# V copied by ScalarE, an earlier edge merge and x2 store, and another order of group 0 in the first stage of a hybrid decoder layer

## The edit

Six edits, all of them to the order of work or to the engine that does it; what is computed stays.

- The copy of V from its bank (`v_out`) goes from VectorE to ScalarE, where it stands between the decays.
- Pool copies the edge of group g to group g + 1 at the start of group g, as soon as the decays of group g exist; before it did so at the start of group g + 1.
- SyncE issues the store of the fourth residual ahead of the load of `u4` for channel block 3, and the store of the first `x2st` half ahead of `load_h(i0 + 6)`.
- VectorE computes the fourth residual before `head_out(g, 1)` and `head_sums(g, 3)`.
- In group 0 TensorE turns x tiles 4 and 5 before the third "ca" chunk.
- In group 0 VectorE has another order of state steps, "ca" gates, turned x tiles and heads.

```diff
@@ sync @@
             load_h(i0 + 4)
             load_h(i0 + 5)
+            store_h(i0 + 3)
             load_u4(g, 3)
-            store_h(i0 + 3)
+            if g < 3:
+                store_x2(g - 1, 0)
             load_h(i0 + 6)
             if g < 3:
-                store_x2(g - 1, 0)
                 store_x2(g - 1, 1)
@@ pool @@
         for g in range(NG):
             i0 = 4 * g - 4
+            if g < 3:
+                e.wait_ge(*W("edge", g, 3))
+                e.tensor_copy(out=elm[:, g + 1, :, 0:1], in_=elm[:, g, :, 4:5]).then_inc(*N("elm0", g + 1))
             if g:
-                e.wait_ge(*W("edge", g - 1, 3))
-                e.tensor_copy(out=elm[:, g, :, 0:1], in_=elm[:, g - 1, :, 4:5]).then_inc(*N("elm0", g))
                 rstd(1, i0, W("ss1", i0))
@@ pe @@
         for c in range(4):
             updates(0, c)
+        transposes(4, "xT", "xnT")
+        transposes(5, "xT", "xnT")
         in_chunk(0, "ca", 2)
         in_chunk(0, "ca", 3)
-        for i in range(4, 8):
-            transposes(i, "xT", "xnT")
+        transposes(6, "xT", "xnT")
+        transposes(7, "xT", "xnT")
@@ act @@
+        def v_out(g, s):
+            e.wait_ge(*W("in_ps", g, "v", s))
+            if g:
+                e.wait_ge(*W("o_ps", g - 1, 3))
+            a(V[:, s, :], B.at(("v", g, s))[:], AF.Copy).then_inc(*N("v", g, s))
...
-            for h in H4:
-                decays(g, h)
+            v_out(g, 0)
+            v_out(g, 1)
+            decays(g, 0)
+            v_out(g, 2)
+            decays(g, 1)
+            v_out(g, 3)
+            decays(g, 2)
+            decays(g, 3)
@@ dve @@
-        def v_out(g, s):
-            e.wait_ge(*W("in_ps", g, "v", s))
-            if g:
-                e.wait_ge(*W("o_ps", g - 1, 3))
-            e.tensor_copy(out=V[:, s, :], in_=B.at(("v", g, s))[:]).then_inc(*N("v", g, s))
...
             log_sums(g, 0)
-            v_out(g, 0)
             log_sums(g, 1)
-            v_out(g, 1)
             qk_head(g, 0)
             log_sums(g, 2)
-            v_out(g, 2)
             qk_head(g, 1)
             log_sums(g, 3)
             if g:
                 z_scaled(g - 1, 0)
-            v_out(g, 3)
...
                 state_step(0, 0)
+                state_step(0, 1)
+                x_turned(4)
+                state_step(0, 2)
                 conv_in(0, 2)
-                state_step(0, 1)
-                conv_in(0, 3)
-                state_step(0, 2)
-                x_turned(4)
                 state_step(0, 3)
                 x_turned(5)
+                conv_in(0, 3)
+                x_turned(6)
+                x_turned(7)
                 head_sums(0, 0)
                 head_sums(0, 1)
-                x_turned(6)
                 head_out(0, 0)
                 head_sums(0, 2)
-                x_turned(7)
                 head_out(0, 1)
...
             x2_turned(i0)
+            residual(i0 + 3)
             head_out(g, 1)
             head_sums(g, 3)
-            residual(i0 + 3)
             head_out(g, 2)
```

## The program it belongs to

```python
proj = rmsnorm(h, norm_mix) @ w_in            # 1024 -> 3072: q, f, v, og, ca, cg (512 each)
forget = lb + (1 - lb) * sigmoid(fg)
o, s_new = hgrn2_scan(silu(q), 1 - forget, v, log(forget), s0)   # 4 heads, 128x128 state
#   b = cumsum(log f); scores = mask(q exp(b) . k exp(-b)); o = scores @ v + (q exp(b)) @ s
o_a = rmsnorm(o, hgrn_out_norm) * silu(og)
u = ca * sigmoid(cg)                          # causal depthwise convolution, width 31
z = conv(u) + bias
o_b = silu(layernorm(z))
h = h + concat(o_a, o_b) @ w_out
xn2 = rmsnorm(h)
h = h + (silu(xn2 @ w_gate) * (xn2 @ w_up)) @ w_down             # 1024 -> 2816 -> 1024
h = h + sigmoid(rmsnorm(h) @ w_ple_gate) * (p @ w_ple_proj)
y = rmsnorm(h)
```

## The kernel as it stood

| | before |
|---|---|
| time, median of 3 | 1006.65 us (1006.5 to 1006.82) |
| the profiled execution's own time | 1006.92 us |
| its span, slowest core | 1005.4 us (cores 1002.2 to 1005.4) |
| mean granted TensorE clock | 0.967 and 0.970 on the two dies |
| PE busy over the span | 911.4 us (91%) |
| DVE, ACT, POOL busy | 450.7, 380.5, 172.5 us |
| 0 to 440 us: PE, DVE, ACT, POOL busy | 363.9, 233.0, 228.2, 93.8 us |

### Profiler output for the unedited kernel

How to read it: one execution, slowest core, us unless ns; L and a number is a source line. 1 busy time by engine, 2 the same in 40 slices (tenths; PEclk the granted TensorE clock), 3 DMA queues, 4 the chain that set the end, 5 groups by cost and what they waited for, 6 DMA issues and landing times.

```text
span 1005.4 us, 16551 instructions; the slowest of 8 cores (1002.2 to 1005.4 us)
## 1 busy us (share of the span) xinstructions
PE 911.4 (91%) x5547; PEld 464.8 (46%) x5547; DVE 450.7 (45%) x669; ACT 380.5 (38%) x632; POOL 172.5 (17%) x294
## 2 busy tenths in 40 slices
PE   3986969895988899999899999999999999999994
PEld 2443425342444454444357464554654444444442
DVE  3345376455644665569931221211222444444444
ACT  2563673556354644542242111111212333333333
POOL 5312210310031113121302000000000221122111
PEclk9997999988898999999899999999999999999999
DMA  9943535610372746496117985050241212231211
GB/s 181 161 122 93 83 66 160 183 64 11 96 201 43 151 152 176 147 172 174 46 53 103 173 124 84 1 85 1 36 90 52 90 59 75 89 90 58 77 57 53
DMA packets 69530, 98.78 MB, mean 98 GB/s; under 512 B 4091, under 2 KB 52923, under 8 KB 69433
## 3 DMA queue, kind: packets, MB, share of 16 engines
q1 hardware_dynamic: 40009, 68.33, 23.1%
q0 software_dynamic: 29440, 29.40, 21.1%
HBM read 100.83 MB, written 27.13 MB: 127 GB/s over the span
## 4 chain that ended last, share of the span: by engine, by line
PE 73%; DVE 10%; issue 7%; ACT 4%; DMA 3%; POOL 1%; SPq 1%; DVEq 0%; ACTq 0%; POOLq 0%
PE pg L827 29%; PE pg L1091 16%; PE pg L687 9%; PE pg L1116 6%; PE pg L800 5%; DVE L L1611 2%; PE pg L719 2%; PE pg L1124 1%; DMA h1s<-hst 1%; DMA x2s<-x2st 1%; DMA xst<-xp 1%; DVE V L1712 1%; DVE ctmp L1855 1%; PE pt L669 1%; PE pt L1105 1%
## 5 line engine op out<-in xcount | busy, mean ns | idle before, releaser
L827 PE MATMUL pg<-xn2T,slot 128*128 128x512 bf16 (+1 forms) x1600 | 291.4, 344 | 0.0
L827 PEld LDWEIGHTS pg<-xn2T,slot 128*128 128x128 bf16 x1600 | 156.0, 98 | 131.7 <-issue 7.7
L1091 PE MATMUL pg<-wdn,hid 128*128 128x512 bf16 (+1 forms) x748 | 166.6, 380 | 0.0
L1841 DVE TENSOR_TENSOR hid<-hid,pg 128x512 bf16<-128x512 bf16 (+1 forms) x110 | 65.3, 594 | 208.6 <-PE pg L827 203.4
L1143 ACT ACTIVATE hid<-pg 128x512 bf16<-128x512 f32 (+1 forms) x110 | 57.3, 521 | 235.5 <-PE pg L827 235.5
L1091 PEld LDWEIGHTS pg<-wdn,hid 128*128 128x128 bf16 (+1 forms) x748 | 73.0, 99 | 84.3 <-issue 0.4
L687 PE MATMUL pg<-xnT_odd,win 128*128 128x512 bf16 x256 | 64.2, 407 | 9.7 <-DVE V L1712 4.8
L687 PE MATMUL pg<-xnT_even,win 128*128 128x512 bf16 x256 | 65.1, 414 | 6.3 <-DVE V L1712 3.0
L1116 PE MATMUL pg<-wpgs,xn3T 128*128 128x512 bf16 (+1 forms) x272 | 64.3, 379 | 3.0 <-DVE xn3T L1991 3.0
L1984 DVE TENSOR_TENSOR hd<-hd,pg 128x512 f32<-128x512 f32 (+1 forms) x34 | 23.4, 687 | 82.1 <-PE pg L1091 77.1
L490 POOL TENSOR_SCALAR ss<-ss 128x1 f32<-128x1 f32 (+1 forms) x68 | 13.6, 200 | 251.9 <-ACT junk L1143 197.7
(11 more groups left out here) (224 smaller groups left out, 1131.1 us busy)
## 6 DMA issues: line engine op xcount, KB each, us to landing
u<-uds SPq DMA_DIRECT2D x64, 135.0 KB, 3.2
hst<-xp SPq DMA_DIRECT2D x16, 512.0 KB, 4.9
h1s<-hst SPq DMA_DIRECT2D x16, 512.0 KB, 4.4
hd<-h1s SPq DMA_DIRECT2D x16, 512.0 KB, 4.1
yp<-yb SPq DMA_DIRECT2D x16, 512.0 KB, 2.9
xst<-xp SPq DMA_DIRECT2D x11, 512.0 KB, 8.1
win<-w_in POOLq DMA_DIRECT2D x5, 1024.0 KB, 23.5
slot<-wg POOLq DMA_DIRECT2D x5, 1024.0 KB, 13.2
```

The source lines that it names most:

```text
L827: ins = e.matmul(bk[:, :cn], lhsT=w[:, k, 128 * n:128 * n + 128], rhs=xn2T[min(col, 3)][:, k, c0 - 512 * min(col, 3):c0 - 512 * min(col, 3 ...
L1091: ins = e.matmul(bk[:r, :], lhsT=hid[:, k, tok(i)], rhs=wd[:, k, 512 * half:512 * half + 512], start=(k == 0), stop=(k == 21))
L1841: e.tensor_tensor(out=h_, in0=h_, in1=B.at(("ff", k_, 1))[:, :cn], op=ALU.mult).then_inc(*N("hid", k_))
```

## On the chip

New time over old: 0.9645, so faster.

The changed kernel is faster: the ratio to the kernel before is 0.9645, with a 95% interval of 0.9617 to 0.9672. On 1006.65 us that is 35.7 us, or about 971 us (single executions of 971.59 and 970.15 us; the median of all its executions, 983.76 us, holds two in which cores of one die ran at a lower clock, and the ratio leaves those out).

The account below looks back on a forecast made before the run. The first 400 us were taken as bound by a chain between TensorE, VectorE and ScalarE. Terms 5 + 2 + 8 + 6 + 4 + 2 = 27 us, taken as 24, gave 983 us, range 974 to 994 us.

Parts of the forecast that it names:

- what TensorE waits for is lost: First 400 us: TensorE's waits in the chain with VectorE and ScalarE are lost time; feed-forward stages behind should only shift.
- 2 us for group 0, as weights and x still have to arrive: Group 0: turning x tiles 4 to 7 before the head work gains 2 us, as weights and x must still arrive.
- 6 us for the x2 store: Groups 1 and 2: moving the x2 store ahead removes most of the 8.1 us x2st waits, 6 us.
- 4 us for the earlier fourth residual: The earlier fourth residual frees a bank for the convolution, gaining 4 of 5.7 us of waits.
- 8 us for V on ScalarE: Four groups: V copies leave VectorE, ScalarE takes them nearly free between decays, banks come free earlier; 8 us.
- 5 us for the early edge in group 2 and 2 us in group 1: Early edge copy ends VectorE's idling before the gains: 5 of 10 us in group 2, 2 us in group 1.
- Some of these hide each other, so I take 24: Whole kernel: the terms sum to 27 us but partly hide each other, so the gain is taken as 24 us.
- the discount: Whole kernel: the cut from the terms' sum of 27 us to 24 us for gains hiding each other.

## Afterwards

### Why the gain was half as large again as forecast

The cause of the measured 35.7 us is that TensorE lost 26.1 us of idle time, nearly all in the first stage, and needed 9.3 us less for the same matmuls, as its granted clock was lower for less of the time (mean 0.97 before, 0.98 after): busy time 911.4 to 902.1 us for the same 5547 matmuls, all else of the span 94.0 to 67.9 us. The forecast had 24 us and no term for the clock. The largest parts are SyncE's order of stores (with the former order put back alone the kernel lost 11.6 us) and the order of group 0 (7.9 us). A difference between two kernels is uncertain by about 3 to 3.5 us by the intervals of their ratios.

- **The premise, "what TensorE waits for is lost", was short by the clock.** It priced each wait at its own length. TensorE's granted clock is at one of two levels here, 1.0 (2.4 GHz) or 0.5 (1.2 GHz), and after long waits the records show 0.5 (0.50 between 245 and 255 us of the kernel before, in its 10.0 us wait and behind it). Behind the 3.2 us wait for `x2st` in group 1 16 matmuls took 5.81 us (4.39 to 5.81 by core); with that wait filled by matmuls that nobody reads, and not removed, they took 3.62 us on every core, and the whole kernel of before, filled so in five places, ran 8.8 us faster (ratio 0.9913, 0.989 to 0.9937). That is a direct measure of the missing term in the kernel before. The Trainium skill, "TensorE: Matmul & The Clock Gate", Part 1, gives start to start times of 426.7 ns (gated) and 215.7 ns for a matmul of 512 columns; the trace agrees at full clock, with 16 matmuls in 3.62 us (226 ns each, the last one's tail included), and at the lower clock with weight loads of such a block that start 0.43 us apart (226.46, 226.89, 227.31 us of the kernel after, behind its 5.92 us wait).
- **"2 us for group 0, as weights and x still have to arrive" was the worst term.** The trace names no transfer among TensorE's waits there. TensorE waited 3.0 + 1.7 + 3.4 us for VectorE's turned tiles 4 to 7, against one wait of 1.5 us after the change, and the matmuls behind took 5.30 us for 3.61 (3.61 us on two cores of the kernel after, 4.2 to 4.4 us on four others). With group 0 alone put back into its former order the kernel lost 7.9 us (ratio 0.9723). The rows for this were in the trace: of the 15.2 us of waits for turned tiles only the 10.0 us one was priced from its row, and the 3.4 us ahead of group 1's f block stand under another line.
- **"6 us for the x2 store" was half of what it brought.** The mechanism was right: SyncE could issue the x2 store only when a residual's store of 5.5 us had landed, as it stood 5.1 us for that ahead of a load that came first in its list. With SyncE's former order put back alone the kernel lost 11.6 us; TensorE waited 10.6 us for x2st, and the block of 16 matmuls behind one of the waits took 4.95 us for 3.62, with the clock at 0.50 for the first part of it. The 8.1 us of waits should have been taken nearly whole, and 0.8 to 2.2 us of lower clock in each of two groups added.
- **"4 us for the earlier fourth residual" was right, within the error**: putting it back along with SyncE's order cost 16.1 us against 11.6 us for SyncE's order alone, so 4.5 us.
- **"8 us for V on ScalarE" was near**: with the copies back on VectorE the kernel lost 6.2 us. ScalarE did take them nearly free (0.58 us each, in gaps of over 2 us). But the 12 us of waits for V did not vanish: 7.6 us of them came back as waits for `og`, which ScalarE writes behind its last decay.
- **"5 us for the early edge in group 2 and 2 us in group 1" was too much in group 2**: with Pool's copy back in its former place the kernel lost 3.2 us (ratio 0.9677, 0.9656 to 0.9698; 4 us by the span averaged over the cores, 971.6 against 967.6 us). In group 2, 10 us of idle time were booked to VectorE, but the sample tile's load, square and norm came to nearly the same moment; TensorE waits 5.9 us for it even now, and 2.6 us were won (3.0 us on the mean of the cores). Group 1 gave 1.7 us.
- **"Some of these hide each other, so I take 24" went the wrong way.** The parts put back one at a time (group 0, the stores with the residual, V, the edge) cost 7.9 + 16.1 + 6.2 + 3.2 = 33.4 us of 35.7, with no sign that they hide each other. The error of that sum by the ratios is some 9 us, as the change's own ratio is in all four differences; the spans averaged over the eight cores are steadier and say the same, 8.4 + 16.0 + 6.3 + 3.9 = 34.6 us of 36.4.

Term by term, measured less forecast: store +5.6, group 0 +5.9, residual +0.5, V -1.8, edge -3.8 us, the discount +3 and the 2.3 us that no single part carries; together 11.7 us. Of these only the store and group 0, and the edge with the other sign, stand out of the error, so what the forecast missed by is above all these two terms, sized too small by 11.5 us. An estimate from the rows is that 2.4 to 6 us of that are the lower clock (0.8 to 1.7 us in group 0, 0.8 to 2.2 us behind each of two waits for `x2st`), and that the rest are waits priced too low: at 2 us in group 0, where 8.1 less 1.5 us went, and at 6 us for the store, where 8.1 us went. The clock is not one more item beside these but runs through them, the first two above all.

### What to carry to other kernels

In a stage bound by TensorE's waits, price a wait of some microseconds as its length plus what the matmuls behind it lose at the lower clock, which the trace shows at once by comparing the same block behind a wait and elsewhere (here 4.4 to 5.8 us, by core, against 3.62 us for 16 matmuls). Where a wait can't be taken away, matmuls that nobody reads, put into the bank that comes next, can buy that part back: 8.8 us of 1007 here, though not behind every wait (below). And before a wait is credited to the engine that is named, look for what else would have ended at the same moment; before it is written off, go through every entry of the list and not the longest alone.

### What the runs showed that was not expected

- Filling a wait did not always keep the clock. In group 2 of the filled kernel 42 matmuls (9.23 us) stood in the 10 us wait, yet the 16 matmuls of the next block took 4.89 us, with clock 0.66 between 245 and 250 us; three waits of 1.09, 0.52 and 0.52 us lay between. Two of the eight cores, with waits of about the same length (0.96, 0.52 and 0.52 us on one), had the block in 3.63 us at clock 1.00. What tells these cores from the others was not tried.
- Where the clock falls differs from core to core of one and the same kernel. Between 65 and 70 us it was 1.00 on two cores of the changed kernel and 0.54 to 0.71 on the other six; between 75 and 80 us it was 1.00 on two cores and 0.50 to 0.73 on the others. With group 0's former order it was 1.00 on three cores and 0.66 on five between 65 and 70 us. So a block's time on a single core, such as 5.81 or 3.61 us, is one draw, and two kernels are compared over all cores or by the whole time.
